# Eight-core decoder layer: sequence products ahead of own-token products behind the first FFN, and the passing weight slots given up

## The chip, the cores and the metric

The kernel runs as one program on the 8 cores of one Trainium2 chip. The metric is the device time in microseconds of the slowest core. Every core reads all weights from HBM through its own 16 DMA engines; the cores exchange nothing. All times are from core 7, the slowest of the profiled execution, unless another is named.

## What is computed

One layer of a decoder on 512 tokens of width 1024, in float32:

```
x = x + 0.5 * swiglu(rms_norm(x, g1), w_gate1, w_up1, w_down1)          # first FFN, width 2816
h = rms_norm(x, g_mix)
proj = h @ w_in
c_q, c_kv, k_rope, q_d, k_d, v_d, g_a, g_b = split(proj)                 # 384, 256, 32, 3x512, 3x512, 3x512, 1024, 1024
y_a = MLA(rms_norm(c_q) @ w_uq, rms_norm(c_kv) @ w_ukv, rope) @ w_br_mla # 8 heads, causal
y_b = dilated_mixture(q_d, k_d, v_d, rel_bias) @ w_br_dil                # 3 groups of 8 heads, strides 1, 4, 16
x = x + (sigmoid(g_a + b_a) * y_a + sigmoid(g_b + b_b) * y_b) @ w_out
x = x + 0.5 * swiglu(rms_norm(x, g2), w_gate2, w_up2, w_down2)          # second FFN
y = rms_norm(x, g_final)
```

Each core owns 64 tokens. It computes the first FFN, and the keys and values that its tokens attend to, for more tokens than its own (all 512, or 384 or 128 of them), and everything else for its own 64.

## The kernel before, in words

**Pieces.** All weights come as a stream of 226 pieces, 512 KB each (some 256 to 448 KB), numbered s = 0 to 225. SyncE issues the load of each in this order, on one queue, into slots of [128, 1024] floats. A piece is one of two kinds. A split piece multiplies activations of many tokens: ScalarE rounds it into `w_hi`, VectorE subtracts to get `w_lo` (line 512), and TensorE makes three products per tile (hi by hi, hi by lo, lo by hi). The split runs three pieces ahead of TensorE (`AHEAD`) in four places (`SPLIT`). A direct piece (`OWN_PIECES`) is read by TensorE straight from its slot, with the core's 64 tokens as the standing operand (`own_pair`, line 779; `own_pair_halves`, line 789).

**Order behind the first FFN.** The pieces are `first` (76 to 86: latent, own1, rope), k1 (87 to 90), v1 (91 to 94), then the list `MIDDLE` (95 to 114: v0, own2, k2, v2), uq (115 to 117), the list `MIXED` (118 to 129: k0 with gates between), ukv (130, 131), `LATE` (132 to 143: the other gates, mla_out, beside the attention units), dil_out, out, up2, up2_last and down2 (204 to 225). v0 pieces multiply 384 tokens by three banks (lines 984 to 986), k0 pieces 384 tokens (lines 761 to 763), k1, v1, k2 and v2 are phase pieces on 128 tokens (lines 801 to 803). k0 is the last user of `act_hi` and `act_lo`, the split activations of all tokens. Between pieces TensorE turns staged rows with transposes (`turn_chunk`, line 809): the rows are staged by ScalarE's `drain`, and taken by VectorE as queries or keys.

**Slots.** The ring has 14 slots. In the piece plan each load but the first of a slot waits for the piece that was in its slot before (`BEFORE`): for a split piece until VectorE has split it, for a direct piece until TensorE has used it. Other slots lie in memory that something else uses for part of the program. Their first load waits on a named event: seven passing slots (pieces 91 to 97) lie where keys and values are written later and open when the first FFN is done; eight slots (`raw_act`) lie in the activations and open for piece 142, when the last k0 product is done; eight more (`raw_w`) lie in `w_hi` and `w_lo` and open for piece 154, when ukv's products are done; the rest follow the attention units. SyncE issues in order, so a load that waits holds all loads behind it.

Of the kernel before, what the change touches and what calls it, by code (L numbers as in the profile page):

```python
# [34 lines left out]
KM = D_MODEL // P  # L35
# [83 lines left out]
def _lay_out_stream():  # L119
# [37 lines left out]
MLA_SLOTS, PASSING = 4, 7  # L157
PASSING_FROM, ACT_FROM, W_FROM = S["first"] + RAW + 1, S["mixed"] + 24, S["late"] + RAW + 8
# [3 lines left out]
                        (S["ukv"] - 1,) * MLA_SLOTS + (S["mixed"],) + (S["uq"] - 5,) * 2))  # L162
# [35 lines left out]
(Q_OWN1, Q_K1, Q_OWN2, Q_K2, Q_UQ), STAGES = range(5), 4  # L198
# [3 lines left out]
V0_AT = {n: i for i, n in enumerate(n for n, name in enumerate(MIDDLE) if name == "v0")}  # L202
K0_AT = {n: i for i, n in enumerate(n for n, name in enumerate(MIXED) if name == "k0")}
K0_BANK = MLA_K_BANK = (1, 0, 1, 0)
MLA_V_BANK = (4, 5, 6, 3)
# [87 lines left out]
def decoder_layer(nc, x_t, positions, rel_bias, gains_in, rows_in, tables, causal_in, onehot_in, mask_in, weights, skew, y_t):  # L293
# [19 lines left out]
    with ctx:  # L313
# [236 lines left out]
        def _(sp):  # L550
            def load(s):
# [9 lines left out]
                elif s == ACT_FROM:  # L561

                    sp.wait_ge(piece_done, S["mixed"] + max(K0_AT) + 1)
# [90 lines left out]
        def _(pe):  # L654
# [157 lines left out]
            def turn_chunk(q):  # L812
# [5 lines left out]
                if q == Q_K2:  # L818

                    pe.wait_ge(x_rows_ready, 1)  # L820
                if q == Q_UQ:

# [3 lines left out]
            def score(u):  # L826
                pair = u % PAIRS
                first, second = (bank[n] for n in SCORE_BANKS[u % 2])
                if u == 0:

                    pe.wait_ge(fold_taken, Q_UQ + 1)
                    pe.wait_ge(key_copied, 1)
                    pe.wait_ge(mla_v_taken, 2)
                if u == 1:
                    pe.wait_ge(mla_k_taken, PAIRS)
                if u >= 2:
# [138 lines left out]
            for n, name in enumerate(MIDDLE):  # L975
                s = S["middle"] + n
# [11 lines left out]
                elif name == "own2":  # L988
                    k = SOURCE[s][1]
                    if k == 0:  # L990

                        pe.wait_ge(staged, Q_K1 + 1)
                    own_pair(s, 0, own_act[:, k, :], k == 0, k == KM - 1)
                elif name == "k2":
# [4 lines left out]
                else:  # L999
                    phase_rows(s, bank[7][:, :], SOURCE[s][1])  # L1000
                if n == 5:
# [4 lines left out]
                if n == 10:  # L1006
                    turn_chunk(Q_OWN2)
                if n == 15:
# [3 lines left out]
            pe.wait_ge(staged, Q_OWN2 + 1)  # L1012
            for k in range(KQ):
                own_pair(S["uq"] + k, 0, lq[:, k, :], k == 0, k == KQ - 1)
            for n, name in enumerate(MIXED):
                s = S["mixed"] + n
                if name == "k0":

                    pe.wait_ge(*((staged, Q_K2 + 1), (staged, Q_UQ + 1), (k0_taken, 1), (k0_taken, 2))[K0_AT[n]])
                    sequence_tile(s, bank[K0_BANK[K0_AT[n]]][:, 0:WINDOW], tokens=slice(0, WINDOW))  # L1020
                else:
                    k = SOURCE[s][1]
                    if k == 0:

                        pe.wait_ge(v2_taken, 1)
                    own_pair(s, GATE_BANK[0], own_act[:, k, :], k == 0, k == KM - 1)
                if n == 0:
                    turn_chunk(Q_UQ)

# [3 lines left out]
            for pair in range(PAIRS):  # L1033
                out = bank[MLA_K_BANK[pair]][:, :]

                pe.wait_ge(*((k0_taken, 3), (k0_taken, 4), (mla_k_taken, 1), (mla_k_taken, 2))[pair])
# [8 lines left out]
            for b in range(BLOCKS):  # L1045
                tokens = slice(b * P, (b + 1) * P)

                pe.wait_ge(*((v0_taken, b + 1) if b < WINDOW_BLOCKS else (fold_taken, Q_K2 + 1)))
# [67 lines left out]
        def _(act):  # L1116
# [121 lines left out]
            for n in range(len(MIDDLE)):  # L1238
                advance(S["middle"] + n)
                if n == 0:  # L1240
                    act.wait_ge(piece_done, S["middle"])
                    nc.scalar.activation(v1[:, :], bank[1][:, :], ACT.Copy, scale=root_phase).then_inc(v1_taken, 1)
                if n == 10:
                    act.wait_ge(piece_done, S["middle"] + n)
                    drain(Q_OWN2, bank[0][:, :], root_own)
                if n == 15:
                    act.wait_ge(piece_done, S["middle"] + n)
                    drain(Q_K2, bank[1][:, :], root_phase)
                if n == max(V0_AT) + 1:
                    act.wait_ge(piece_done, S["middle"] + n)  # L1250
                    for b in range(WINDOW_BLOCKS):
                        nc.scalar.activation(v0[:, b, :], bank[4 + b][:, :], ACT.Copy, scale=columns[:, b:b + 1]).then_inc(v0_taken, 1)
            preload(ACT.Exp)
            for n in range(KQ):
                advance(S["uq"] + n)
                if n == 0:
                    act.wait_ge(piece_done, S["uq"])
                    nc.scalar.activation(v2[:, :], bank[7][:, :], ACT.Copy, scale=root_phase).then_inc(v2_taken, 1)
            act.wait_ge(piece_done, S["mixed"])
            act.wait_ge(q_rstd_ready, 1)  # L1260
            drain(Q_UQ, bank[0][:, :], q_rstd)
            for n in range(len(MIXED)):
                advance(S["mixed"] + n)
# [84 lines left out]
        def _(dve):  # L1348
# [278 lines left out]
            for n in range(len(MIDDLE)):  # L1627
# [194 lines left out]
```

## Time and profile before

| what | us |
|---|---|
| median of 3 runs | 641.94 (625.09 to 643.42) |
| the profiled execution, its time | 624.7 |
| its span, first to last instruction, core 7 | 622.9 |
| spans of the 8 cores | 618.4 to 622.9 |
| TensorE busy | 604.0 (97%) |
| VectorE busy | 261.0 (42%) |
| ScalarE busy | 197.1 (32%) |

HBM was read for 115.86 MB in this execution, 188 GB/s over the span. In the page's chain of work that ended last, TensorE holds 85% and DMA 8%. A busy TensorE is not one at its peak, because its products are pipelined and their ends are modelled; a row's start times are surer than its durations.

### The profile page before, as it was taken

How to read it: one execution, taken by the hardware profiler on the slowest of the kernel's cores; microseconds unless marked ns; L12 is line 12 of the kernel's file. 1: busy time of each engine (PE TensorE's matmuls, PEld its weight loads, DVE VectorE, ACT ScalarE, POOL GpSimd, SP SyncE). 2: the span in 40 equal slices, each digit the busy share in tenths (PEclk: the TensorE clock that was granted, in tenths of full speed). 3: DMA queues.
4: the chain of work that ended last, by engine and by line, in shares of the span. 5: the costliest groups of instructions: out<-in, count | busy, mean ns of one | idle time of the engine just before them, and what ended most of it. 6: DMA issues, size and time to landing. Idle time of an engine off the chain costs nothing.

```text
span 622.9 us, 7036 instructions; the slowest of 8 cores (618.4 to 622.9 us)
## 1 busy us (share of the span) xinstructions
PE 604.0 (97%) x2885; PEld 443.9 (71%) x2885; DVE 261.0 (42%) x367; ACT 197.1 (32%) x295; POOL 23.0 (4%) x41
## 2 busy tenths in 40 slices
PE   7999999999999999999999999999999999999975
PEld 5787688887888888888878887775767746533432
DVE  3827754343333244544444453293654246110001
ACT  4723333332222233233324443173460135220200
POOL 0100102310000000000000001000000000000000
PEclk9999999999999999999999999999999999999998
DMA  7995295863444332222224444996957999999994
GB/s 208 299 340 167 68 70 143 115 108 134 137 135 136 101 94 67 73 67 53 71 90 121 126 136 143 327 290 239 281 182 249 286 343 338 317 342 324 323 341 169
DMA packets 36751, 117.56 MB, mean 189 GB/s; under 512 B 5064, under 2 KB 5320, under 8 KB 36720
## 3 DMA queue, kind: packets, MB, share of 16 engines
q1 hardware_dynamic: 34704, 113.28, 57.5%
q0 software_dynamic: 2016, 3.84, 5.6%
q8 instruction: 23, 0.38, 0.2%
q14 instruction: 8, 0.07, 0.0%
HBM read 115.86 MB, written 1.23 MB: 188 GB/s over the span
## 4 chain that ended last, share of the span: by engine, by line
PE 85%; DMA 8%; DVE 4%; ACT 2%; SPq 1%; issue 1%; DVEq 0%; ACTq 0%
PE bank L712 36%; PE bank L779 10%; PE bank L749 6%; PE bank L751 6%; PE bank L750 6%; DMA raw_ring<-in_down 3%; DMA raw_hid<-in_down 3%; PE bank L789 2%; DMA raw_ring<-in_ffn_up 2%; PE bank L761 2%; PE bank L876 2%; PE bank L763 1%; PE bank L762 1%; DVE w_lo L512 1%; PE bank L984 1%; ACT w_hi L501 1%
## 5 line engine op out<-in xcount | busy, mean ns | idle before, releaser
L512 DVE TENSOR_TENSOR w_lo<-raw_ring,w_hi 128x1024 fp32r<-128x1024 f32 (+1 forms) x94 | 104.3, 1117 | 169.2 <-ACT w_hi L501 168.9
L501 ACT ACTIVATE w_hi<-raw_ring 128x1024 fp32r<-128x1024 f32 (+2 forms) x95 | 90.7, 962 | 140.8 <-PE bank L751 63.1
L712 PE MATMUL bank<-act_hi,w_hi 128*128 128x512 f32 x352 | 109.9, 393 | 4.1 <-ACT w_hi L480 3.0
L712 PE MATMUL bank<-act_lo,w_hi 128*128 128x512 f32 x352 | 108.6, 390 | 0.0
L712 PE MATMUL bank<-act_hi,w_lo 128*128 128x512 f32 x352 | 108.5, 389 | 0.0
L712 PEld LDWEIGHTS bank<-act_hi,w_hi 128*128 128x128 f32 x352 | 65.1, 188 | 21.0 <-ACT w_hi L480 3.9
L712 PEld LDWEIGHTS bank<-act_lo,w_hi 128*128 128x128 f32 x352 | 66.0, 188 | 14.3 <-DVE act_lo L1365 0.4
L712 PEld LDWEIGHTS bank<-act_hi,w_lo 128*128 128x128 f32 x352 | 66.0, 188 | 14.0
L749 PE MATMUL bank<-hid_hi,w_hi 128*128 128x512 f32 x176 | 68.6, 390 | 1.0 <-DVE hid_lo L1425 1.0
L751 PE MATMUL bank<-hid_hi,w_lo 128*128 128x512 f32 x176 | 68.5, 389 | 0.0
L750 PE MATMUL bank<-hid_lo,w_hi 128*128 128x512 f32 x176 | 68.5, 389 | 0.0
L749 PEld LDWEIGHTS bank<-hid_hi,w_hi 128*128 128x128 f32 x176 | 33.0, 188 | 8.5 <-issue 1.7
L751 PEld LDWEIGHTS bank<-hid_hi,w_lo 128*128 128x128 f32 x176 | 33.0, 188 | 6.9
L750 PEld LDWEIGHTS bank<-hid_lo,w_hi 128*128 128x128 f32 x176 | 33.0, 188 | 6.8
L1141 ACT ACTIVATE hid_hi<-work 128x512 fp32r<-128x512 f32 x22 | 13.9, 632 | 54.7 <-DVE work L1418 54.7
L1137 ACT ACTIVATE work<-work 128x512 f32<-128x512 f32 x22 | 13.9, 632 | 48.6 <-DVE work L1412 48.6
L779 PE MATMUL bank<-raw_ring,own_act 128*64 128x512 f32 (+1 forms) x120 | 29.0, 590 | 0.0
L1425 DVE TENSOR_TENSOR hid_lo<-work,hid_hi 128x512 fp32r<-128x512 f32 x22 | 15.2, 693 | 15.4 <-ACT hid_hi L1141 15.4
L1124 ACT ACTIVATE act_hi<-x,gains 128x512 fp32r<-128x512 f32 x16 | 11.5, 722 | 25.1 <-DVE x L1430 18.0
L761 PE MATMUL bank<-act_hi,w_hi 128*128 128x384 f32 (+1 forms) x48 | 17.6, 366 | 0.0
L763 PE MATMUL bank<-act_hi,w_lo 128*128 128x384 f32 (+1 forms) x48 | 17.0, 354 | 0.0
L762 PE MATMUL bank<-act_lo,w_hi 128*128 128x384 f32 (+1 forms) x48 | 16.9, 353 | 0.0
(234 smaller groups left out, 635.2 us busy)
## 6 DMA issues: line engine op xcount, KB each, us to landing
raw_ring<-in_ffn_up SPq DMA_DIRECT2D x42, 512.0 KB, 3.7
raw_ring<-in_gates SPq DMA_DIRECT2D x16, 512.0 KB, 7.1
raw_ring<-in_ffn_down SPq DMA_DIRECT2D x16, 384.0 KB, 3.2
raw_ring<-in_k SPq DMA_DIRECT2D x12, 512.0 KB, 7.0
raw_ring<-in_ffn_down SPq DMA_DIRECT2D x16, 320.0 KB, 3.0
raw_ring<-in_up SPq DMA_DIRECT2D x10, 512.0 KB, 17.8
raw_ring<-in_down SPq DMA_DIRECT2D x10, 512.0 KB, 19.6
raw_hid<-in_up SPq DMA_DIRECT2D x9, 512.0 KB, 15.0
```

Source lines behind the costliest of these rows:

```text
L501: nc.scalar.activation(out, place, ACT.Copy).then_inc(hi_ready, 1)
L512: nc.vector.tensor_tensor(out, place, hi.bitcast(F32), ALU.subtract).then_inc(lo_ready, 1)
L712: last = nc.tensor.matmul(out, w[:, SPLITS[s] % SPLIT, tile * P:(tile + 1) * P], moving[:, k, :], start=k == 0 and w is w_hi and moving is ...
L749: nc.tensor.matmul(out, hi, hid_hi[:, k, :], start=k == 0, stop=False)
L750: nc.tensor.matmul(out, hi, hid_lo[:, k, :], start=False, stop=False)
L751: last = nc.tensor.matmul(out, lo, hid_hi[:, k, :], start=False, stop=k == KH - 1)
L761: nc.tensor.matmul(out, hi, act_hi[:, k, tokens], start=k == 0, stop=False)
L762: nc.tensor.matmul(out, hi, act_lo[:, k, tokens], start=False, stop=False)
L763: last = nc.tensor.matmul(out, lo, act_hi[:, k, tokens], start=False, stop=k == KM - 1)
L779: done = nc.tensor.matmul(bank[at][diagonal(side), 0:columns.stop - columns.start], rows, raw(s)[:, columns], start=first, stop=last, skip ...
L1137: nc.scalar.activation(work[:, 1, :], work[:, 0, :], ACT.Silu).then_inc(silu_ready, 1)
L1425: nc.vector.tensor_tensor(hid_lo[:, u % KH, :], work[:, 3, :], hid_hi[:, u % KH, :].bitcast(F32), ALU.subtract).then_inc(hid_split, 1)
```

## The change

Behind v1 the order of the pieces becomes: v0, k2 and v2 in pairs behind v0 pieces, four k0 in a row (`VALUES`, 95 to 110), then uq (111 to 113), own2 (114 to 121), the first eight gates (122 to 129) and ukv (130, 131) as before. Banks, turns and the semaphores that they wait for follow the new order; the number of products is the same. `PASSING` becomes 0: pieces 91 to 97 go into the ring. The slots in the activations open for piece 128 instead of 142; the waited event is again the end of the last k0 product. From piece 130 on the stream has the same pieces in the same order.

```diff
-MIDDLE = ("v0", *["own2"] * 4, "v0", *["own2"] * 4, "v0", *["k2"] * 4, "v0", *["v2"] * 4)
-MIXED = ("k0", "gates", "gates") * PAIRS
+VALUES = ("v0", "k2", "k2") * 2 + ("v0", "v2", "v2") * 2 + ("k0",) * PAIRS
...
-                         ("middle", MIDDLE), wide("uq", KQ), ("mixed", MIXED), wide("ukv", 2), ("late", LATE),
+                         ("values", VALUES), wide("uq", KQ), wide("own2", KM), ("gates_a", ("gates",) * KM), wide("ukv", 2), ("late", LATE),
...
-MLA_SLOTS, PASSING = 4, 7
-PASSING_FROM, ACT_FROM, W_FROM = S["first"] + RAW + 1, S["mixed"] + 24, S["late"] + RAW + 8
+MLA_SLOTS, PASSING = 4, 0
+PASSING_FROM, ACT_FROM, W_FROM = S["first"] + RAW + 1, S["ukv"] - 2, S["late"] + RAW + 8
...
-K0_BANK = MLA_K_BANK = (1, 0, 1, 0)
-MLA_V_BANK = (4, 5, 6, 3)
+K0_BANK, MLA_K_BANK, MLA_V_BANK = (7, 4, 5, 6), (4, 5, 6, 1), (4, 5, 0, 3)
...
-                    sp.wait_ge(piece_done, S["mixed"] + max(K0_AT) + 1)
+                    sp.wait_ge(piece_done, S["uq"])
...
+            pe.wait_ge(lq_ready, 1)
+            pe.wait_ge(v2_taken, 1)
+            for k in range(KQ):
+                own_pair(S["uq"] + k, 1, lq[:, k, :], k == 0, k == KQ - 1)
+            pe.wait_ge(staged, Q_K2 + 1)
+            for k in range(KM):
+                own_pair(S["own2"] + k, 0, own_act[:, k, :], k == 0, k == KM - 1)
+                if k == 3:
+                    turn_chunk(Q_UQ)
+            pe.wait_ge(k0_taken, 1)
+            for k in range(KM):
+                own_pair(S["gates_a"] + k, GATE_BANK[0], own_act[:, k, :], k == 0, k == KM - 1)
+                if k == 2:
                     turn_chunk(Q_OWN2)
```

On TensorE, behind the last v2 piece, these rows stood before: two products per uq piece, then the first k0 tile. The names in brackets are the semaphores that a row waits for; `raw_loadedN` is the landing in slot N.

```order
L779 MATMUL bank<-raw_hid,lq 64x512 [waits raw_loaded33,staged,lq_ready]
L779 MATMUL bank<-raw_hid,lq 64x512
L779 MATMUL bank<-raw_hid,lq 64x512 [waits raw_loaded34]
L779 MATMUL bank<-raw_hid,lq 64x512
L779 MATMUL bank<-raw_ring,lq 64x512 [waits raw_loaded7]
L779 MATMUL bank<-raw_ring,lq 64x512
L761 MATMUL bank<-act_hi,w_hi 128x384 [waits lo_ready,staged]
```

Now the last k0 tile ends there, and uq and own2 follow behind it. They come from the ring.

```order
L759 MATMUL bank<-act_hi,w_lo 128x384
L775 MATMUL bank<-raw_ring,lq 64x512 [waits raw_loaded13,v2_taken,lq_ready]
L775 MATMUL bank<-raw_ring,lq 64x512
L775 MATMUL bank<-raw_ring,lq 64x512 [waits raw_loaded0]
L775 MATMUL bank<-raw_ring,lq 64x512
L775 MATMUL bank<-raw_ring,lq 64x512 [waits raw_loaded1]
L775 MATMUL bank<-raw_ring,lq 64x512
L775 MATMUL bank<-raw_ring,own_act 64x512 [waits raw_loaded2,staged]
```

The uq products moved behind k0, and the own2 products with them.

SyncE's loads around the opening of the activations' slots stood like this before, from the last of the late gates on. `lo_ready` is the split of the slot's last piece, `piece_done` the end of a piece's products.

```order
L574 DMA raw_ring<-in_gates 128x1024 [waits piece_done]
L574 DMA raw_ring<-in_mla_out 128x1024 [waits piece_done]
L574 DMA raw_ring<-in_mla_out 128x1024 [waits lo_ready]
L574 DMA raw_act<-in_mla_out 128x1024 [waits piece_done]
L574 DMA raw_act<-in_mla_out 128x1024
L574 DMA raw_act<-in_dil_out 128x1024 x4
```

Now the loads from k0 (107) on stand like this; the first `raw_act` row is piece 128, and the row ahead of it holds pieces 125 to 127.

```order
L570 DMA raw_ring<-in_k 128x1024 [waits lo_ready] x4
L570 DMA raw_ring<-in_uq 128x1024 [waits lo_ready] x3
L570 DMA raw_ring<-in_own 128x1024 [waits lo_ready] x8
L570 DMA raw_ring<-in_gates 128x1024 [waits lo_ready] x3
L570 DMA raw_ring<-in_gates 128x1024 [waits piece_done] x3
L570 DMA raw_act<-in_gates 128x1024 [waits piece_done]
L570 DMA raw_act<-in_gates 128x1024
L570 DMA raw_act<-in_ukv 128x1024 x2
L570 DMA raw_act<-in_gates 128x1024 x4
L570 DMA raw_ring<-in_gates 128x1024 [waits piece_done] x4
```

The activations' slots moved from the mla_out pieces to the gates, and three ring slots that wait for uq pieces stand directly ahead of them.

## Rows read from the trace of the kernel before

**Rows 1.** The page's slices: DMA engines' busy share in tenths, 40 slices.
```profile
DMA  7995295863444332222224444996957999999994
```

**Rows 2.** Busy time by stage: PE, PEld, DVE, ACT, POOL, PEclk, DMA share, GB/s.
```profile
444.00:484.00 40.00, 40.00 (x199) 29.94 (x199) 20.54 (x33) 15.60 (x19) 1.03 (x2) 1.00 0.74 242
484.00:500.00 16.00, 16.00 (x68) 10.60 (x66) 5.31 (x8) 3.00 (x6) 0.00 (x0) 1.00 0.91 283
484.00:547.00 63.00, 61.90 (x355) 37.69 (x351) 25.54 (x51) 21.77 (x57) 0.00 (x0) 1.00 0.98 319
547.00:587.00 40.00, 39.92 (x204) 14.95 (x206) 2.51 (x5) 6.85 (x13) 0.00 (x0) 1.00 1.00 329
587.00:618.00 31.00, 24.24 (x183) 11.42 (x179) 1.28 (x3) 0.69 (x2) 0.00 (x0) 1.00 0.87 299
```

**Rows 3.** TensorE's timeline, down2: start, us, instruction, idle before it and releaser.
```profile
592.14 1.08 PE L789 MATMUL bank<-raw_ring,hid_act 128*64 128x256 f32 x8 [0.42 <-DMA raw_ring<-in_down]
...
616.63 1.08 PE L789 MATMUL bank<-raw_hid,hid_act 128*64 128x256 f32 x8 [0.18 <-DMA raw_hid<-in_down]
```

**Rows 4.** TensorE's waits over the span: us in total, times, longest.
```profile
PE bank L789 <- DMA raw_ring<-in_down: 3.9, 9, 0.8
...
PE bank L789 <- DMA raw_hid<-in_down: 2.5, 8, 0.6
```

**Rows 5.** SyncE's timeline: start of the first issue, time to the last one's end.
```profile
447.76 12.76 SPq L574 DMA_DIRECT2D raw_ring<-in_ukv  x2
...
483.85 0.80 SPq L574 DMA_DIRECT2D raw_act<-in_mla_out  x2
```

**Rows 6.** Single issues (windows at 460.0 and 483.5 us): KB, us to landing.
```profile
raw_ring<-in_ukv SPq DMA_DIRECT2D x1, 512.0 KB, 3.6
raw_act<-in_mla_out SPq DMA_DIRECT2D x1, 512.0 KB, 6.2
```

**Rows 7.** The page's DMA issues: KB each, median us to landing.
```profile
raw_hid<-in_down SPq DMA_DIRECT2D x8, 512.0 KB, 18.2
```

**Rows 8.** TensorE's timeline, the pieces that the change moves and their neighbours.
```profile
433.30 3.65 PE L779 MATMUL bank<-raw_ring,own_act 128*64 128x512 f32 x16
...
441.12 0.60 PE L809 MATMUL bank<-const,work 128*128 128x128 f32 x4
441.48 0.48 PE L801 MATMUL bank<-w_hi,act_hi 128*128 128x512 f32 x1
...
447.13 0.39 PE L984 MATMUL bank<-w_hi,act_hi 128*128 128x512 f32 x1
...
457.35 1.94 PE L779 MATMUL bank<-raw_hid,lq 128*64 128x512 f32 x8
...
460.08 0.44 PE L761 MATMUL bank<-act_hi,w_hi 128*128 128x384 f32 x1
...
464.49 0.63 PE L809 MATMUL bank<-const,work 128*128 128x128 f32 x4
465.04 1.94 PE L779 MATMUL bank<-raw_ring,own_act 128*64 128x512 f32 x8
466.91 0.45 PE L761 MATMUL bank<-act_hi,w_hi 128*128 128x384 f32 x1
...
485.61 0.50 PE L1039 MATMUL bank<-lat_hi,w_hi 128*128 128x512 f32 x1
```

**Rows 9.** Timelines of VectorE, ScalarE and TensorE around the splits of v1.
```profile
414.46 3.49 DVE L512 TENSOR_TENSOR w_lo<-raw_hid,w_hi 128x1024 fp32r<-128x1024 f32 x3
...
443.62 1.72 DVE L1536 COPY dil_q<-bank 64x256 f32<-64x256 f32 x4
...
412.77 2.95 ACT L501 ACTIVATE w_hi<-raw_hid 128x1024 fp32r<-128x1024 f32 x3
...
415.74 0.50 PE L801 MATMUL bank<-w_hi,act_hi 128*128 128x512 f32 x1 [0.48 <-DVE w_lo L512]
```

**Rows 10.** GB/s in 40 slices of 468 to 484 us.
```profile
GB/s 72 123 184 297 338 420 287 420 369 451 399 358 164 72 72 51 195 236 358 317 379 430 318 307 389 410 348 123 41 0 0 154 0 123 348 389 410 410 410 440
```

More of the change, by code:

```diff
@@ L195 @@
 _lay_out_slots()
[L198 removed]
+(Q_OWN1, Q_K1, Q_K2, Q_UQ, Q_OWN2), STAGES = range(5), 4
 LATENT_AT, ROPE_AT = tuple(n for n, name in enumerate(FIRST) if name == "latent"), FIRST.index("rope")
[L202 to L205 removed]
+V0_AT = {n: i for i, n in enumerate(n for n, name in enumerate(VALUES) if name == "v0")}
+K0_AT = {n: i for i, n in enumerate(n for n, name in enumerate(VALUES) if name == "k0")}
+K0_BANK, MLA_K_BANK, MLA_V_BANK = (7, 4, 5, 6), (4, 5, 6, 1), (4, 5, 0, 3)
 SCORE_BANKS = ((4, 5), (0, 1))
@@ L974, in _ @@
             pe.wait_ge(key_copied, 1)
-            for n, name in enumerate(MIDDLE):
-                s = S["middle"] + n
+            for n, name in enumerate(VALUES):
+                s = S["values"] + n
                 if name == "v0":
@@ L999, in _ @@
                 else:
-                    phase_rows(s, bank[7][:, :], SOURCE[s][1])
-                if n == 5:
+                    if K0_AT[n]:
+                        pe.wait_ge(v0_taken, K0_AT[n])
+                    sequence_tile(s, bank[K0_BANK[K0_AT[n]]][:, 0:WINDOW], tokens=slice(0, WINDOW))
+                if n == 3:
                     pe.wait_ge(fold_taken, Q_K1 + 1)
@@ L1034, in _ @@
                 out = bank[MLA_K_BANK[pair]][:, :]
-                pe.wait_ge(*((k0_taken, 3), (k0_taken, 4), (mla_k_taken, 1), (mla_k_taken, 2))[pair])
+                pe.wait_ge(*((k0_taken, 2), (k0_taken, 3), (k0_taken, 4), (staged, Q_UQ + 1))[pair])
                 for k in range(KKV):
@@ L1237, in _ @@
                 advance(S["v1"] + n)
-            for n in range(len(MIDDLE)):
-                advance(S["middle"] + n)
+            for n in range(len(VALUES)):
+                advance(S["values"] + n)
                 if n == 0:
-                    act.wait_ge(piece_done, S["middle"])
+                    act.wait_ge(piece_done, S["values"])
                     nc.scalar.activation(v1[:, :], bank[1][:, :], ACT.Copy, scale=root_phase).then_inc(v1_taken, 1)
[L1243 to L1248, printed above, removed]
+                if n == 6:
+                    act.wait_ge(piece_done, S["values"] + n)
+                    drain(Q_K2, bank[0][:, :], root_phase)
                 if n == max(V0_AT) + 1:
-                    act.wait_ge(piece_done, S["middle"] + n)
+                    act.wait_ge(piece_done, S["values"] + n)
                     for b in range(WINDOW_BLOCKS):
                         nc.scalar.activation(v0[:, b, :], bank[4 + b][:, :], ACT.Copy, scale=columns[:, b:b + 1]).then_inc(v0_taken, 1)
+                if n == min(K0_AT):
+                    act.wait_ge(piece_done, S["values"] + n)
+                    nc.scalar.activation(v2[:, :], bank[1][:, :], ACT.Copy, scale=root_phase).then_inc(v2_taken, 1)
             preload(ACT.Exp)
[L1254 to L1259, printed above, removed]
-            act.wait_ge(q_rstd_ready, 1)
-            drain(Q_UQ, bank[0][:, :], q_rstd)
-            for n in range(len(MIXED)):
-                advance(S["mixed"] + n)
+            act.wait_ge(piece_done, S["own2"])
+            act.wait_ge(q_rstd_ready, 1)
+            drain(Q_UQ, bank[1][:, :], q_rstd)
+            act.wait_ge(piece_done, S["gates_a"])
+            drain(Q_OWN2, bank[0][:, :], root_own)
+            for n in range(KM):
+                advance(S["gates_a"] + n)
             def gate_tanh(branch):
@@ L1625, in take_k0 @@
                 nc.vector.tensor_tensor(k0[:, pair, :], bank[K0_BANK[pair]][:, 0:WINDOW], rstd[:, 0:WINDOW], ALU.mult).then_inc(k0_taken, 1)
-            for n in range(len(MIDDLE)):
-                advance(S["middle"] + n)
+            for n in range(len(VALUES)):
+                advance(S["values"] + n)
                 if n == 0:
                     take_keys(Q_K1, k1)
-                if n == 6:
+                if n == 4:
                     dve.wait_ge(x_turned, 1)
                     nc.vector.tensor_copy(x_rows[:, :], bank[3][:, :]).then_inc(x_rows_ready, 1)
-                if n == 11:
+                if n == 7:
+                    take_keys(Q_K2, k2)
+                if n - 1 in K0_AT:
+                    take_k0(K0_AT[n - 1], S["values"] + n)
+            take_k0(PAIRS - 1, S["uq"])
+            rotate_queries()
+            take_queries()
+            for n in range(KM):
+                advance(S["gates_a"] + n)
+                if n == 3:
                     dve.wait_ge(folded, Q_OWN2 + 1)
```

49 lines of the change are left out of this document (11 added, 38 removed).

## The prediction

> **What bounds the kernel now.** I read the page first: TensorE is busy 97% of the span, but the DMA engines stand at nine tenths from slice 33 on [rows 1], so the bound may change on the way. The busy times by stage show where: from 444 to 484 us the DMA engines are busy for 74% of the time, from 484 to 587 us for 98 to 100%, at 319 to 329 GB/s, and the lower share after 587 us holds the end of all loading [rows 2]. TensorE's timeline of the end shows who waits for whom. From 592.14 us on a transfer ends a gap ahead of 17 down2 pieces, of 0.42 us at the first and 0.18 us at the last; TensorE's last product starts at 616.63 us, 0.18 us after its piece came in [rows 3]. The waits of TensorE for down2 pieces sum to 3.9 and 2.5 us [rows 4]. So the last 30 us are a transfer chain, and this chain has had no pause since about 484 us. Where the chain starts is seen in SyncE's issues: the transfer of piece 142 (mla_out 2) goes out at 483.85 us [rows 5]. The program holds it back until the last product on the sequence's activations is done, since it goes into the space of those activations. It lands 6.2 us after its issue [rows 6], at 490.05 us, behind pieces still under way. The down2 pieces stand in the queue for up to 18.2 us in the median [rows 7].
>
> The end is therefore: landing of piece 142, plus the time that the 83 pieces behind it take on the DMA engines, plus a short tail. The change leaves those 83 pieces and the tail alone. The question is when piece 142 lands.
>
> **What moves on TensorE.** The products are the same, in another order. The sixteen split pieces v0, k2, v2 and k0 come first, then 19 own-token pieces in a row (uq, own2, the first gates). What stood ahead of the end of k0 and now stands behind it is, from TensorE's rows [rows 8]: two groups of four own2 pieces, of which the second is shown, 3.6 us each (3.65 in the row, 16 products), 7.2 us; the turn behind them, 441.12 to 441.48, 0.4 us; three uq pieces, 457.35 to 460.08, 2.7 us; the turn of the queries, 464.49 to 465.04, 0.55 us; eight gate pieces in pairs of 1.87 us (465.04 to 466.91), 7.5 us. Together 18.3 us. The products on ukv start at 485.61 us, when k0 and all of these are done, and they should start there again: the sum of the work is unchanged. The last k0 product then ends at 485.61 - 18.3 = 467.3 us instead of about 483.8, where SyncE's next issue follows it [rows 5].
>
> **What happens to the splits.** A phase piece (k2, v2) costs TensorE 1.4 us (5.65 us for four, 441.48 to 447.13) [rows 8]. VectorE's share is 1.16 us (3.49 us for three) and ScalarE's 0.98 us (2.95 us for three) [rows 9]. In the old stretch of eight such pieces TensorE lost 0.48 us to a split once [rows 9]. In the new order they come in pairs between v0 pieces of over 4 us, so I take 0 and keep 4 us as the bound, one such gap of 1 us per pair. The copies of k0's results go to four banks and hide under the next k0 piece of 4.4 us (460.08 to 464.49); nothing of them lies open.
>
> **What happens to the transfers.** Two rules change. The seven passing slots go, so up to the opening of the activations' space only the 14 slots of the ring are there. And that space opens for piece 128 instead of 142. Until k0 the ring does: a v0 or k0 piece takes over 4 us of TensorE, a transfer at 319 GB/s takes 1.64 us, and the loads run 14 pieces ahead. But pieces 111 to 124 are the last that it can hold until TensorE has used an own-token piece: piece 125 (gates 3) goes into the slot of piece 111 (uq 0), and SyncE, which issues in order, waits there. Piece 124 needs the split of k0's last piece, which runs three pieces ahead, at about the start of k0, 467.3 - 17.4 = 450 us (four k0 pieces of 4.35 us); it lands by about 456. From there to 468 us SyncE waits and the DMA engines stand still. The activations' space, open at 467.3, does not help, since piece 128 is queued behind 125 to 127.
>
> Piece 125 is issued when uq 0 is done: 467.3 + 0.9 = 468.2 us. Queues are then empty, as before the issue of ukv's second piece at 460.2, which landed after 3.6 us [rows 5, 6]: it lands at 471.9 us. Then all is open: 126 and 127 follow within 2 us, 128 to 135 go into the new space, 136 on wait for own2 pieces, each used in 0.9 us. Piece 142 lands 17 pieces of 0.524 MB (8.91 MB) later. At the rates of [rows 2], 319 and 329 GB/s, that is 27.9 and 27.1 us; I take 27.5. So piece 142 lands at 499.4 us against 490.05: **9.4 us later**. The early opening gains 15.6 us (468.2 against 483.85), but 17 more pieces have to go through.
>
> The page DMA: Bandwidth & Descriptors of the Trainium skill, section Specifications, gives a core's share of HBM as about 358 GB/s. By that estimate the 8.91 MB take 24.9 us and the loss is 6.8 us. The trace's own long stretches stay under it, and the sum above goes by them.
>
> **Who waits for late pieces.** Piece n now lands at 471.9 + 1.62 (n - 125). Gates 3 (125) is needed near 481, ukv's first piece (130) lands at 480.0, and with 1.1 us of ScalarE and 1.2 us of VectorE is ready by 483, 2.6 us before 485.61. Its place in VectorE's order is behind the queries' copies of own2, which start after the turn at about 480.8 and take 1.72 us [rows 9]: still in time, but with little room. The late gates are first needed behind ukv's products, when ten pieces more have landed. TensorE should reach the last third of up2_last as before and run out of pieces there, near 584 us, instead of at 592. The tail behind the last landing is unchanged. So the span is 622.9 + 9.4 = 632.3 us, and against the profiled execution's 624.7 us the time is 634.1 us, 1.5% more. That execution is near the lowest of the three runs, 625.09 to 643.42 us; the median 641.94 stands 2.8% over it, and the same spread lies on my number.
>
> **Rivals.**
> *Faster.* If piece 125 did not have to wait for uq 0, or the queue refilled before k0 ended, so that 125 was under way by 459 us, piece 142 would land as early as before; from there each microsecond is a gain, until the 6.4 us of waits [rows 4] are gone: 618.3 us at best. For it speaks that the DMA engines pause for a quarter of 444 to 484 us [rows 2]; against it that the slot's user sits behind k0. 0.04.
> *Hidden.* If the 17 pieces run at 410 GB/s, which fortieths of a 16 us stretch reach [rows 10] but no row of [rows 2], they take 21.7 us: loss 3.6 us, time 628. 0.08.
> *Splits.* If they cost 1 us per pair, k0 ends 4 us later and each microsecond moves piece 125: loss 13.4 us, time 638. 0.12.
> *Slow stream.* At 283 GB/s, the rate of 484 to 500 us [rows 2], the pieces take 31.5 us: loss 13.4 us as well. 0.06.
> *Clock.* TensorE's granted clock stays at 1.00 (the level of 2.4 GHz) at the end, though it is busy 24.24 of 31 us there [rows 2]. With waits on more pieces it could fall to the level of 1.2 GHz; a piece then takes 1.8 us instead of 0.9, more than its transfer, and some 28 pieces lose 0.2 us each: 5.6 us on top, time 640. The page TensorE: Matmul & The Clock Gate, section on HAM oscillation, tells of matmuls that wait for transfers between tiles and fall back to the low rate. The stretch of 592.14 to 616.63 us, in just this regime at 1.00 [rows 2, 3], speaks against. 0.06.
>
> **How the numbers follow.** The likeliest, a loss of 6.5 to 11.5 us (631 to 636 us), has 0.64. Faster and slower by over 2% begin at 12.5 us, about what a measurement of this kernel tells from no change. Slower are splits, slow stream and clock: 0.24. Faster has 0.04, the rest is within: 0.72. For the range I go down to 627, under the hidden case, and up to 652, since the executions of one kernel spread by 3% upward (634.1 by 643.42/624.7 is 653).
>
> **What would show it.** In the new profile: the last k0 product ends near 467.3 and ukv starts near 485.6 us; SyncE shows a wait from about 452 to 468 ahead of a gates piece, and the DMA engines idle for over 10 us there; from 472 us they are full; TensorE's waits for pieces start near 584 us and sum to about 16 us (6.4 + 9.4). I am wrong if the DMA engines do not stop ahead of 468, if TensorE reaches ukv well after 486, or if the stream from 472 on is faster than 350 GB/s.

## The result, and the profile after

The changed kernel takes 637.31 us (median of 4 runs, 636.66 to 654.58). The kernel before, run beside it, takes 633.52 us (4 runs, 624.28 to 643.42). In some executions a few cores run at a lower granted clock and pull the whole time up, so ratios here leave the slowed executions out, and "full-clock cores" below are the spans of all cores with a mean granted clock of 0.99 or more, averaged over a kernel's executions. The ratio is **1.0199, 95% interval 1.0169 to 1.0228**: slower, by an amount whose interval contains 2%. The profiled execution is one of 637.18 us with a span of 635.4 us on core 4, 12.5 us over the 622.9 us of before's core 7. The forecast was 634.1 us, 9.4 us of loss.

By the full-clock cores the changed kernel has 633.2 us (30 spans), and the kernel before 621.2, 621.2 and 621.0 us on the chips of three series (108, 42 and 56 spans). The loss to be explained is 12.0 us, with 9.4 forecast.

The page of the changed kernel, the rows that answer to [rows 1]:

```profile
span 635.4 us, 7039 instructions; the slowest of 8 cores (631.5 to 635.4 us)
DMA  8994295644443322222224424899559999999993
GB/s 235 275 347 156 69 69 135 125 107 134 133 132 133 100 79 71 67 71 66 76 91 126 129 73 133 256 289 317 165 138 321 350 338 313 345 331 316 335 324 132
```

In [rows 1] the slices 29 to 31 (436 to 483 us) stand at 9, 5 and 7. Here (445 to 492 us) they stand at 5, 5 and 9, and from there on all are full. The busy times by stage, columns and stages as in [rows 2] (core 4), with four stretches more:

```profile
444.00:484.00 40.00, 39.79 (x203) 26.62 (x201) 12.17 (x26) 9.18 (x12) 1.03 (x2) 1.00 0.62 182
484.00:500.00 16.00, 14.91 (x62) 10.46 (x64) 6.97 (x9) 4.55 (x7) 0.00 (x0) 1.00 1.00 337
484.00:547.00 63.00, 60.73 (x350) 37.58 (x350) 27.69 (x53) 23.33 (x59) 0.00 (x0) 1.00 0.99 333
547.00:587.00 40.00, 37.79 (x182) 12.61 (x184) 2.02 (x4) 6.36 (x10) 0.00 (x0) 1.00 1.00 329
587.00:618.00 31.00, 21.02 (x143) 8.63 (x145) 0.62 (x1) 0.48 (x1) 0.00 (x0) 1.00 1.00 331
452.00:456.00 4.00, 4.00 (x25) 4.00 (x25) 1.18 (x2) 1.26 (x2) 0.00 (x0) 1.00 0.78 251
456.00:468.00 12.00, 12.00 (x69) 10.32 (x69) 1.67 (x3) 0.00 (x0) 0.00 (x0) 1.00 0.01 4
468.00:484.00 16.00, 15.79 (x76) 5.23 (x72) 5.67 (x18) 2.43 (x3) 1.03 (x2) 1.00 0.98 284
618.00:630.00 12.00, 8.11 (x64) 3.69 (x60) 0.18 (x1) 0.00 (x0) 0.00 (x0) 1.00 0.55 193
```

From 456 to 468 us the DMA engines move 4 GB/s: they stand still, and 12 us of the 40 in the first row are gone. From 468 us on they are full to the end, which now reaches past 618 us. The first 16 us behind the restart run at 284 GB/s, the rest at 329 to 337. From 484 to 618 us TensorE is busy for 119.5 us instead of 126.1, and its granted clock stays at 1.00. SyncE's issues around the pause, as in [rows 5]:

```profile
448.84 20.11 SPq L570 DMA_DIRECT2D raw_ring<-in_gates  x6
468.99 0.92 SPq L570 DMA_DIRECT2D raw_act<-in_gates  x2
469.95 0.96 SPq L570 DMA_DIRECT2D raw_act<-in_ukv  x2
470.96 2.96 SPq L570 DMA_DIRECT2D raw_act<-in_gates  x4
473.97 2.77 SPq L570 DMA_DIRECT2D raw_ring<-in_gates  x4
476.78 9.88 SPq L570 DMA_DIRECT2D raw_ring<-in_mla_out  x4
```

The first row holds the pause: six gate pieces in 20.11 us. Its fourth is piece 125, which goes out at 466.9 us, and the only issue between 466.5 and 467.2 us lands as the next row says, in us from issue to landing:

```profile
raw_ring<-in_gates SPq DMA_DIRECT2D x1, 512.0 KB, 4.1
```

Piece 142 goes out at 482.97 us, as the third of the four mla_out pieces. It is the only issue under way from 483.05 to 484 us, and lands 18.5 us later, at 501.5 us:

```profile
raw_ring<-in_mla_out SPq DMA_DIRECT2D x1, 512.0 KB, 18.5
```

What ended last around 470 us, in the chain of work of the changed kernel (start, us, what), and TensorE's first product on ukv in its timeline, with the idle time ahead of it:

```profile
465.85 2.75 PE bank L775 x12
...
469.95 12.75 DMA raw_act<-in_ukv
482.72 1.07 ACT w_hi L497
483.81 1.24 DVE w_lo L508
485.09 0.50 PE bank L1030
```

```profile
485.09 0.50 PE L1030 MATMUL bank<-lat_hi,w_hi 128*128 128x512 f32 x1 [1.30 <-DVE w_lo L508]
```

K0 is done at 465.85 us, where the three uq pieces begin. The first piece of ukv lands 12.75 us after its issue, is split, and TensorE waits 1.30 us for it. Then TensorE's waits for pieces (us, times, longest), in answer to [rows 4], and the first and the last gaps at the end, in answer to [rows 3]:

```profile
PE bank L785 <- DMA raw_hid<-in_down: 4.7, 8, 1.3
...
PE bank L785 <- DMA raw_ring<-in_down: 3.2, 6, 1.2
PE bank L775 <- DMA raw_w<-in_up_last: 2.8, 4, 1.0
PE bank L785 <- DMA raw_w<-in_down: 1.8, 3, 1.0
PE bank L775 <- DMA raw_ring<-in_up_last: 1.7, 3, 0.7
PE bank L1030 <- DVE w_lo L508: 1.3, 1, 1.3
PE bank L785 <- DMA raw_act<-in_down: 1.2, 3, 0.7
...
PE bank L775 <- DMA raw_act<-in_up_last: 0.2, 1, 0.2
```

```profile
580.50 0.87 PE L775 MATMUL bank<-raw_ring,rstd 128*64 128x384 f32 x4 [0.62 <-DMA raw_ring<-in_up_last]
...
629.12 1.08 PE L785 MATMUL bank<-raw_hid,hid_act 128*64 128x256 f32 x8 [0.17 <-DMA raw_hid<-in_down]
```

The waits for transfers sum to 15.6 us, against 6.4 before. They now begin at 580 us, in up2_last, not at 592 us in down2. The last piece's product starts at 629.12 us, 0.17 us behind its transfer; in [rows 3] it is 616.63. The difference, 12.5 us, is the whole difference of the spans. So the end is still the transfer chain, 12.5 us later.

### The profile page after: what moved, and what is told of

Same layout as the page of the kernel before. It is cut to its first block, busy times and chain, and to the rows that moved or that the text cites. A ratio compares the mean times of both kernels' runs of the same rounds, so it can differ in the third digit from the quotient of the medians.

```text
span 635.4 us, 7039 instructions; the slowest of 8 cores (631.5 to 635.4 us)
## 1 busy us (share of the span) xinstructions
PE 605.0 (95%) x2885; PEld 443.0 (70%) x2885; DVE 261.1 (41%) x367; ACT 197.2 (31%) x295; POOL 23.1 (4%) x41
## 4 chain that ended last, share of the span: by engine, by line
PE 80%; DMA 12%; DVE 4%; ACT 2%; SPq 1%; issue 1%; DVEq 0%; ACTq 0%
PE bank L708 35%; PE bank L775 7%; PE bank L745 6%; PE bank L746 6%; PE bank L747 6%; DMA raw_hid<-in_down 3%; DMA raw_ring<-in_down 3%; DMA raw_w<-in_up_last 3%; DMA raw_act<-in_ukv 2%; DMA raw_ring<-in_ffn_up 2%; PE bank L785 2%; PE bank L871 2%; PE bank L757 1%; PE bank L759 1%; PE bank L758 1%; DVE w_lo L508 1%
## 5 line engine op out<-in xcount | busy, mean ns | idle before, releaser
L508 DVE TENSOR_TENSOR w_lo<-raw_ring,w_hi 128x1024 fp32r<-128x1024 f32 (+1 forms) x100 | 111.6, 1123 | 170.8 <-ACT w_hi L497 170.4
L497 ACT ACTIVATE w_hi<-raw_ring 128x1024 fp32r<-128x1024 f32 (+2 forms) x101 | 97.0, 969 | 137.0 <-PE bank L747 63.0
L775 PE MATMUL bank<-raw_ring,own_act 128*64 128x512 f32 (+1 forms) x104 | 24.5, 585 | 0.0
L1684 DVE SCALAR_TENSOR_TENSOR work<-bank,norms,work 128x512 f32<-128x512 f32 (+1 forms) x3 | 2.1, 707 | 42.7 <-PE bank L775 42.7
## 6 DMA issues: line engine op xcount, KB each, us to landing
raw_hid<-in_up SPq DMA_DIRECT2D x9, 512.0 KB, 19.4
```

Of the source, the lines that this page charges most:

```text
L497: nc.scalar.activation(out, place, ACT.Copy).then_inc(hi_ready, 1)
L508: nc.vector.tensor_tensor(out, place, hi.bitcast(F32), ALU.subtract).then_inc(lo_ready, 1)
L775: done = nc.tensor.matmul(bank[at][diagonal(side), 0:columns.stop - columns.start], rows, raw(s)[:, columns], start=first, stop=last, skip ...
```

## The experiments

The theory (theory 1 in the texts below): the end is the landing of the last piece, which follows from when the stream starts for good and how many pieces must go through from there. The chief rival: the new order costs TensorE time in itself, or the passing slots are missed for another reason. The names of the runs: "old" is the order of before, "new" that of the change. Four of the kernels were run in a first series without a single full-clock core. Its medians, 672.9 to 674.0 us against 672.3 for the kernel before, allow no verdict, and all four are repeated below.

### One half of the change at a time

**The passing slots taken away, in the old order.**

```diff
-MLA_SLOTS, PASSING = 4, 7
+MLA_SLOTS, PASSING = 4, 0
```

> The kernel before with the seven passing slots given up and nothing else. Theory 1 (the stream's restart: the end is set by when the activations' slots open, 483.8 us, and by how many pieces are behind them, 84): the ring of 14 holds every piece up to 141 by that time with or without the passing slots, so piece 142 is issued at about 483.8 us again and the time is unchanged, within 0.3%. Theory 2 (the slots: prefetch given up is what the change costs): most of the 12 us of the change show here, a ratio of 1.01 to 1.02. Also to be seen: the loads of v1 are issued at about 387 instead of 380 us, with no wait of TensorE for them under theory 1.

> The kernel before with the seven passing slots given up and nothing else, on another chip. Theory 1 (restart of the stream): at 483.8 us the ring of 14 holds every piece up to 141 with or without the passing slots, piece 142 is issued at about 483.8 us, and the ratio is 1.000 (0.997 to 1.003). Theory 2 (the given-up slots are the cost): 1.01 to 1.02. The loads of v1 go out at about 387 instead of 380 us.

Measured in the second series: ratio 0.9991, interval 0.9966 to 1.0016; full-clock cores 621.2 us (62 spans) against 621.2. Busy times of 456 to 468 us (columns of [rows 2]), first in the kernel before, core 7, then in this one, core 1:

```profile
456.00:468.00 12.00, 12.00 (x61) 7.70 (x60) 6.82 (x17) 6.01 (x7) 1.03 (x2) 1.00 0.41 117
```

```profile
456.00:468.00 12.00, 12.00 (x60) 7.61 (x59) 6.35 (x14) 6.43 (x9) 1.03 (x2) 1.00 1.04 336
```

The transfers that had gone early now run at 336 GB/s in a stretch that had 117 GB/s before, and all are through ahead of 484 us, where piece 142 is let out. In the old order the seven slots are worth nothing.

**The sixteen split pieces first, in the old kernel.** The four k0 pieces ahead of all gates, nothing else moved:

```diff
-MIXED = ("k0", "gates", "gates") * PAIRS
+MIXED = ("k0",) * PAIRS + ("gates",) * KM
```

> The kernel before with the four k0 pieces ahead of the eight gate pieces that were between them; the slots as before, passing slots included, the activations' slots still open for piece 142. Theory 1: six gate pieces move behind the end of k0, which comes 5.6 us earlier (478.2 us), but the ring blocks at the gates and SyncE reaches piece 142 only with 6 pieces less through; the last landing moves from the 616 us of before to about 621, the time rises by 5 us, ratio 1.008 (1.004 to 1.011). Theory 2: no slot was given up, so no change. Theory 3 (TensorE or the splits lose in the new order): k0 pieces in a row show gaps on TensorE, and ukv starts later than 485.6 us.

> The kernel before with the four k0 pieces ahead of the eight gate pieces, slots and opening as before. Theory 1: six gate pieces move behind the end of k0; the last landing moves by about 5 us, ratio 1.008 (1.004 to 1.011). Theory 2 (slots): no change. Theory 3 (TensorE or the splits lose in the new order): gaps on TensorE in the k0 row, ukv later than 485.6 us.

Measured: its lowest time is 1.0084 times the lowest of before (629.35 and 624.08 us), without an interval; full-clock cores 624.8 us (26 spans), 3.6 us over before, where 5 were forecast. From 468 to 484 us its DMA engines are half idle. The kernel before, core 7, then this one, core 1:

```profile
468.00:484.00 16.00, 16.00 (x86) 12.43 (x86) 5.86 (x7) 1.06 (x1) 0.00 (x0) 1.00 0.78 265
```

```profile
468.00:484.00 16.00, 16.00 (x88) 11.75 (x88) 6.45 (x15) 1.06 (x1) 0.00 (x0) 1.00 0.51 145
```

TensorE is busy for the full 16.00 us in both. So part of the loss comes from the place of k0 alone, as transfers that don't run, not as work of TensorE.

**The new order with the seven passing slots kept.**

```diff
-MLA_SLOTS, PASSING = 4, 0
-PASSING_FROM, ACT_FROM, W_FROM = S["first"] + RAW + 1, S["ukv"] - 2, S["late"] + RAW + 8
+MLA_SLOTS, PASSING = 4, 7
+PASSING_FROM, ACT_FROM, W_FROM = S["first"] + RAW + 1, S["ukv"] - 1, S["late"] + RAW + 8
```

> The changed kernel with the seven passing slots back and the activations' slots opening for piece 129 instead of 128. Four of the passing slots can be used a second time, so four pieces more are through when k0 ends. Theory 1: the stream restarts at about 466 us with piece 129 instead of 125, four pieces of 1.64 us are 6.6 us, and SyncE does not wait for the first uq piece, 0.9 us: 7.4 us less than the changed kernel, ratio to before 1.008 (1.005 to 1.012). Theory 2: the time of before is restored in full, ratio 1.00. Theory 3: no gain, 1.02.

> The changed kernel with the seven passing slots back and the activations' slots opening for piece 129 instead of 128. Theory 1: the stream restarts at about 466 us with piece 129 instead of 125; four pieces of 1.64 us and 0.9 us of waiting for the first uq piece, 7.4 us less than the changed kernel, ratio to before 1.008 (1.005 to 1.012). Theory 2: 1.00. Theory 3: 1.02.

> The changed order with the seven passing slots kept, once more, for a ratio. Theory 1 (the end is the landing chain and seven pieces more go through in the pause): cores at 625.5 us, ratio 1.007. Rival (the new order of the products costs in itself): 1.020.

Measured: the second series has no ratio (full-clock cores 625.5 us, 24 spans, against 621.2). The third has **1.0071, interval 1.0053 to 1.0089**, and 625.7 us (30 spans) against 621.0. SyncE's timeline in it, core 3:

```profile
441.16 11.52 SPq L570 DMA_DIRECT2D raw_ring<-in_gates  x6
465.58 0.33 SPq L570 DMA_DIRECT2D raw_act<-in_gates  x1
465.95 0.91 SPq L570 DMA_DIRECT2D raw_act<-in_ukv  x2
```

All six ring gates are out by 452.7 us; the pause ends at 465.6 with a piece of the activations' space. That piece is 129, where the changed kernel restarts with piece 125: four pieces more are through ahead of it, not seven as the last of the three texts has it. The first two had forecast 7.4 us from these four and from a shorter wait. The loss falls from 12.0 to 4.7 us. The slots that are worth nothing in the old order are worth 7.5 us in the new one.

### The rule of the pause

Two kernels take the same 1.3 MB away, once ahead of the pause and once behind it. Half of the columns of five pieces are then missing, so they do not compute the layer. The edit in the loads of the changed kernel, for the second with the bounds 136 and 141:

```diff
-                sp.dma_start(raw(s), weights[name][at, :, column:column + WIDTH[s]]).then_inc(raw_loaded[SLOT[s]], 16)
+                width = WIDTH[s] // 2 if 115 <= s < 120 else WIDTH[s]
+                sp.dma_start(raw(s)[:, 0:width], weights[name][at, :, column:column + width]).then_inc(raw_loaded[SLOT[s]], 16)
```

> The changed kernel, in which the five pieces 115 to 119 load only the first half of their columns (the other half of their products is computed from what the slot held). They pass ahead of the pause at 456 us; 1.3 MB less. Theory 1 (the end is the landing chain that starts with piece 125, and the pause swallows all that comes ahead of it): nothing changes, ratio to the kernel before 1.020, span as in the changed kernel; the pause begins up to 4 us earlier. Rival (the total of bytes over the whole second half counts, the pause has little part in it): 1.3 MB at 329 GB/s are 4.0 us less, ratio 1.0135.

> The changed kernel, in which the five pieces 136 to 140 load only the first half of their columns (the other half of their products is computed from what the slot held). They pass behind the restart. Theory 1: the landing of piece 142 and of all behind it moves 4.0 to 4.6 us earlier (1.3 MB at 329 or 284 GB/s), ratio to the kernel before 1.013 to 1.0135, TensorE's waits for up2_last and down2 pieces 4 us less. Rival (the loss is TensorE's own, from the split pieces or the order of products, and the late pieces only follow): no change, 1.020.

Measured, full-clock cores: ahead of the pause **633.1 us** (22 spans), behind the restart **629.5 us** (12 spans); the changed kernel has 633.2. Neither has a ratio. The lowest time of the first is 1.0148 of the lowest before (636.44 and 627.15 us), which lies between the two forecasts and decides nothing; the cores do. The same bytes are worth nothing ahead of 456 us and 3.7 us behind 468 us. The rival of the total bytes falls. So does that of TensorE's own loss, which forecast no change for the second kernel.

### The rest of the loss: one small load behind the restart

The final gain is a load of 0.26 MB (two broadcast rows) that GpSimd issues when the queries are rotated. This comes later in the new order, at 470.86 us, into the refill. The queues' lines of 470 to 480 us in the changed kernel, core 4 (packets, MB, share of 16 engines; then the load, KB each, median us to landing):

```profile
q1 hardware_dynamic: 701, 2.55, 90.7%
q0 software_dynamic: 95, 0.26, 9.4%
...
sumsq<-in_rows POOLq DMA_DIRECT2D x2, 128.0 KB, 8.8
```

**Left out**, in the changed kernel and then in the kernel before (both lose the same lines):

```diff
-            pool.wait_ge(q_rotated, 1)
-            for half in range(2):
-                row = 2 * R_FINAL + half
-                pool.dma_start(final_gain[diagonal(half), :],
-                               rows_in[row:row + 1, :].to_broadcast([OWN, WIDE])).then_inc(final_gain_loaded, 16)
...
-            dve.wait_ge(final_gain_loaded, 32)
```

> The changed kernel without the load of the final gain (0.26 MB, which GpSimd issues at 470.86 us, as two broadcasts of a row), so the output lacks the right final gain. Theory A (this load slows the stream's first 16 us, 284 GB/s against 329 later): the stretch of 468 to 484 us comes to 310 GB/s or more and the last landing comes 2 us or more earlier, ratio 1.016 or less. Theory B (the slow restart is the stream's own; the load costs only its bytes, 0.26 MB at 329 GB/s): 0.8 us less, ratio 1.0185, and the stretch stays under 295 GB/s.

> The kernel before without the load of the final gain, so the output lacks the right final gain. In the old order this load goes out at 464.6 us, ahead of the issue of piece 142 at 483.85 us, into a stretch in which the DMA engines are not full. Theory A: it costs nothing there, ratio 1.000, cores at 621.2 us. Theory B (the load or its wait costs in any place): 1.7 us less, ratio 0.997.

Measured: in the changed kernel full-clock cores **631.5 us** (30 spans), 1.7 less, which is 1.0166 of the 621.2 us of before. The ratio of the runs is 1.0118, interval 1.0082 to 1.0154, and does not agree with the cores: the two runs of the kernel before in it (627.15 and 627.5 us) are 2.4 us and more above its profiled one, so it is too low. Theory A had asked for 2 us or more and theory B for 0.8, and 1.7 lies between them. In the kernel before 620.8 us (38 spans) against 621.0: nothing, or 0.2 us.

**Moved to before the pause**, with the whole result:

```diff
-        q_turned = sumsq[:, :].rearrange("p (a n) -> p a n", a=2)
+        q_turned = rstd[:, :].rearrange("p (a n) -> p a n", a=2)
...
-            pool.wait_ge(q_rotated, 1)
+            pool.wait_ge(key_folded, 1)
...
                 dve.wait_ge(trig_turned, 2)
+                dve.wait_ge(k0_taken, PAIRS)
```

> The changed kernel, complete, in which the final gain (0.26 MB) is loaded some 30 us earlier, ahead of the pause instead of just behind the restart. For that the queries are rotated in the space of the keys' scale (rstd), which k0's copies have left by then. Theory A (the load just behind the restart costs its bytes and slows the pieces beside it): as without the load, cores 1.7 us under the changed kernel's 633.2, so 631.5 us, ratio to the kernel before 1.0165 (1.0199 less 1.7/622), and over 310 GB/s in 472 to 488 us. Theory B (what no_final_gain_load gained came from elsewhere, for instance from the shorter tail without the wait for that load): 633 us, ratio 1.020, and under 300 GB/s in that stretch.

Measured: ratio **1.0150, interval 1.0128 to 1.0172**, full-clock cores 631.5 us (28 spans). GpSimd's timeline on core 6 and the busy times of 472 to 488 us on core 4 of this kernel, and then the same stretch of the kernel without the load, core 2:

```profile
433.02 1.03 POOL L646 DMA_DIRECT2D sumsq<-in_rows  x2
```

```profile
472.00:488.00 16.00, 16.00 (x76) 8.08 (x71) 8.71 (x19) 3.44 (x4) 0.00 (x0) 1.00 0.99 320
```

```profile
472.00:488.00 16.00, 15.60 (x72) 7.59 (x69) 8.90 (x19) 3.44 (x4) 0.00 (x0) 1.00 0.99 316
```

And in the changed kernel, core 4:

```profile
472.00:488.00 16.00, 14.70 (x71) 6.43 (x70) 7.79 (x18) 3.06 (x4) 0.00 (x0) 1.00 0.97 298
```

Over the eight cores this stretch has 297 GB/s in the changed kernel, 316 without the load and 318 with the load moved. So the load costs 1.7 us in its place behind the restart; the 0.8 us that its bytes take is less than half of that. The forecast of theory A was met for the cores and, within the interval, for the ratio.

### A better order of the same pieces

If what counts is the end of the last pause, then k0 should come earlier by less, so that the refill never dries up. Two gate pieces ahead of each k0 piece, in the kernel before:

```diff
-MIXED = ("k0", "gates", "gates") * PAIRS
+MIXED = ("gates", "gates", "k0") * PAIRS
...
-PASSING_FROM, ACT_FROM, W_FROM = S["first"] + RAW + 1, S["mixed"] + 24, S["late"] + RAW + 8
+PASSING_FROM, ACT_FROM, W_FROM = S["first"] + RAW + 1, S["mixed"] + 26, S["late"] + RAW + 8
...
+            take_k0(PAIRS - 1, S["ukv"])
```

> The kernel before with each pair of gate pieces ahead of its k0 piece instead of behind it, so the end of k0 comes two gate pieces (1.9 us) later, at 485.7 us, and the activations' slots open for piece 144 instead of 142. Theory 1, in the other direction than the change: two pieces more are through, worth 3.3 us of stream, for 1.9 us of delay: the last landing comes 1.4 us earlier or a little more, ratio 0.9975 (0.994 to 0.999), faster than both kernels; TensorE's waits for down2 pieces sum to about 5 instead of 6.4 us. Theory 2 and 3: no change, or a loss of up to 1.9 us since the activations open later.

> The kernel before with each pair of gate pieces ahead of its k0 piece, opening for piece 144 instead of 142, and the end of k0 1.9 us later. Theory 1: two pieces more are through, worth 3.3 us, for 1.9 us of delay: ratio 0.9975 (0.994 to 0.999), faster than both kernels, and TensorE's waits for down2 pieces sum to about 5 instead of 6.4 us. Theories 2 and 3: no change, or a loss of up to 1.9 us since the activations open later.

Measured: 1.0007, interval 0.9974 to 1.0041, full-clock cores 621.2 us (58 spans), as before. The gain did not come. One of TensorE's waits says where it may have gone:

```profile
PE bank L809 <- DVE work L1562: 1.3, 1, 1.3
```

The turn of the queries now stands right behind the first gate pieces and waits 1.3 us for VectorE to rotate them. With that turn two gate pieces later (and VectorE's copy of its result as well):

```diff
-                if n == 0:
+                if n == 2:
                     turn_chunk(Q_UQ)
...
-                if n == 2:
+                if n == 4:
                     take_queries()
```

> The old order of the mixed stretch, turned so that two gate pieces stand ahead of each k0 piece, with the queries' turn moved behind two more gate pieces and VectorE's copy of the queries behind it. Theory 1 (landing chain): the transfers' last pause ends earlier, the landing of the last piece comes about 1.4 us earlier, and TensorE no longer waits 1.3 us for the rotated queries: ratio 0.9975 to the kernel before, TensorE's waits for down2 pieces 5.0 us instead of 6.4. Rival (the saved gap turns into TensorE's own lateness, since it is busy 97% of the span): 1.000, with the down2 waits shorter and another wait of the same size ahead of them.

> The same kernel as gates_late_turn, whose cores at a full granted clock came to 619.8 us against 621.2, beside the two others for a ratio. Theory 1: 0.9977 (1.4 us less). Rival: 1.000, the 1.4 us being chance.

Measured: full-clock cores 619.8 us (28 spans) against 621.2 in the first, and in the second ratio **0.9960, interval 0.9944 to 0.9977**, cores 619.4 us (42 spans) against 621.0. TensorE's waits for pieces in the second, core 7:

```profile
PE bank L789 <- DMA raw_hid<-in_down: 3.3, 8, 1.3
PE bank L789 <- DMA raw_ring<-in_down: 2.2, 4, 0.9
```

They sum to 5.5 us instead of 6.4, and the wait for the rotation is gone. With it the activations open earlier, as SyncE's issues behind the two pieces for them show, without the late turn (core 7) and then with it (core 7):

```profile
488.23 1.75 SPq L574 DMA_DIRECT2D raw_act<-in_dil_out  x4
```

```profile
485.59 1.76 SPq L574 DMA_DIRECT2D raw_act<-in_dil_out  x4
```

In the mean of the full-clock cores of these two executions the difference is 1.8 us. This version beats both kernels, by 0.4% over the one before.

## Why the prediction was right and where it was wrong

The mechanism was right; the size of the loss was short by 3 us, and that put the result on the edge of 2% where the forecast was well within. The terms, with each piece's landing taken as the completion of its own load:

| us | forecast | slowest core (4 after, 7 before) | mean of 8 cores |
|---|---|---|---|
| piece 125 issued | 468.2 | 466.9 | 465.9 |
| piece 125 lands | 471.9 | 471.0 | 469.6 |
| 17 pieces | 27.5 | 30.5 | 30.5 |
| piece 142 lands, after | 499.4 | 501.5 | 500.1 |
| piece 142 lands, before | 490.05 | 490.0 | 487.9 |
| loss at piece 142 | 9.4 | 11.4 | 12.2 |
| 83 pieces, after / before | no change | 127.6 / 126.6 | 126.8 / 126.5 |
| loss at the last landing | 9.4 | 12.5 | 12.5 |

- **What moves on TensorE.** Right within 1.5 us: k0 ends at 465.85 us (467.3 forecast), and from there to ukv it is 485.09 - 1.30 - 465.85 = 17.9 us of work (18.3). Piece 125 goes out 1.3 us and lands 0.9 us sooner than forecast, which by itself would have made the loss smaller.
- **Splits.** Taken as 0, and so it was. The k2 and v2 pieces in pairs are done by 449 us, and TensorE is busy for all but 0.1 us of the 24 us that hold most of them. The kernel before (core 7), then the changed one (core 4):

```profile
420.00:444.00 24.00, 23.94 (x108) 15.29 (x107) 9.30 (x11) 8.17 (x9) 1.04 (x2) 1.00 0.72 241
```

```profile
420.00:444.00 24.00, 23.93 (x109) 19.35 (x108) 15.96 (x17) 11.77 (x12) 1.05 (x2) 1.00 0.98 324
```

- **The new wait for ukv**, 1.30 us, is at the place of which the working said "with little room": the piece landed at 482.7 us, not at 480.0. Three of the eight cores have 0.2 us of this wait or none. They end first (631.5 to 631.9 us, the others 633.1 to 635.4), but piece 142 also lands first on them (498.8 to 499.1 us, on the others 499.8 to 501.5). The late landings are behind both; whether the wait costs anything of its own, no run shows.
- **The pause.** Right: SyncE held back the fourth gate piece, and the DMA engines stood still from 456 to 468 us. The space of the activations, open from 466 us, did not help, since its pieces were queued behind 125.
- **The step that failed: the time of the 17 pieces.** "At the rates of [rows 2], 319 and 329 GB/s, that is 27.9 and 27.1 us; I take 27.5." They took 30.5 us, on core 4 and in the mean: 293 GB/s. The rate of a stream in full run was put on one that restarts, and all of the 3.0 us is lost in its first five pieces: piece 130, the first of ukv, lands 11.7 us behind piece 125 where the forecast has 8.1, and the 12 pieces from there to 142 take 18.8 us where it has 19.4. Of the 3.0 us, 1.6 go when the final gain's load is moved (28.9 us then, in the mean), a load that the working had listed nowhere. The other 1.4 us remain when the load is moved; no run takes them apart. The rival "Slow stream" had 31.5 us for the same term, at a chance of 0.06, and three quarters of its price were paid. Its reason, one low rate for all 17 pieces, is not what happened: the stretch of 468 to 484 us ran at 284 GB/s and the next at 337.
- **The landing of piece 142 before**, its issue plus 6.2 us, was right.
- **"The change leaves those 83 pieces and the tail alone."** Almost: they took 0.3 us longer in the mean and 1.1 between the two slowest cores. No run here explains this.
- **The sum** for the slowest cores: 9.4 - 0.9 (piece 125 lands sooner) + 3.0 (17 pieces) + 1.1 (83 pieces) = 12.6 us, against 12.5 between the spans.
- **Waits and clock.** The waits for pieces came to 15.6 us, and the forecast said 16. That is luck: by its own rule, 6.4 us plus the loss, a loss of 12.5 us would have given 18.9. Only 9.2 us of the loss are waits for pieces; 1.3 more are the wait for ukv, and 1.0 is busy time (605.0 us against 604.0). The waits begin at 580 us (584 forecast). The granted clock stayed at 1.00, the level of 2.4 GHz, with TensorE busy for 21.02 of 31 us: the rival "Clock" is refuted. The section on HAM oscillation in TensorE: Matmul & The Clock Gate of the Trainium skill tells of a kernel that falls to the low rate because its matmuls wait for transfers between tiles. Its waits are longer than the 1.3 us that is the longest here, and no row of this trace shows such a fall.
- **The estimate from the skill.** DMA: Bandwidth & Descriptors of the Trainium skill, section Specifications, puts a core's share of HBM at about 358 GB/s. The long stream ran at 329 to 333 here, and no stretch of 16 us that was read had more than 350. The loss by that estimate, 6.8 us, was farther off than the one by rows.

## What to carry to other kernels

When loads run in one order through a ring and the end of the kernel is a chain of transfers, ask for each transfer whether it goes through before or after the last pause of the queue: here 1.3 MB less ahead of it gained 0.1 us, and behind it 3.7 of the 4.0 us that they take. So when work with slow-freeing buffers is moved forward, look at which buffer the first blocked load needs, and how many loads stand behind it; opening a large space early does not help if the load queued first does not go there. And list every queue's small loads that are released by the moved work, since one of them can slide out of an idle stretch into a saturated one. The first pieces behind a pause need a rate of their own in the sum, read from a restart and not from the stream in full run.

## What the hardware showed that was not expected

- A 0.26 MB load that GpSimd issues beside the saturated stream costs 1.7 us at the end, twice what its bytes take at 329 GB/s (0.8 us), and 0.2 us or nothing in a stretch with idle DMA engines. Its packets take no larger share of the engines for a MB than the others (9.4% for 0.26 MB, 90.7% for 2.55 MB in the rows above). The stream is slower behind it rather than beside it: in the mean of eight cores, 470 to 480 us has 297 GB/s with the load and 298 with it moved, but 480 to 488 us has 300 and 331. Why was not tried.
- The first 16 us behind the pause (468 to 484 us) ran at 283 to 312 GB/s on the cores of the changed kernel and of its two versions without the load there, the 16 us behind those at 333 to 348. A part of this is the start itself: on core 4 of the changed kernel the first 1.2 us of the stretch have 154 GB/s at most.
